# Attention phase of a streaming encoder step: keys' and queries' turns placed apart, sample rows loaded and turned during the prompt, index queries turned one group ahead of their scores

## What was changed

Keys and queries of a tile have steps of their own: queries at head 4 of the tile before, keys after head 1 of the tile before. The sample stage's bias product, its key rows and its query rows become steps inside the sparse prompt tiles 4 to 7 (`LATE_AT`); their loads, and the cached keys and values of the first two items, are issued behind the row load of prompt tile 3 of the sparse attention, in the space of the band attention's keys and values. The sample rows have one buffer per kind in place of two, and the stores of the outputs are issued after the second load of it. In the projection, index queries are turned one group ahead of their scores, the last pair starts at group 93 in place of 91, and VectorE expands a tile's queries after four heads of the tile before, in place of ahead of all its heads.

```diff
 EARLY = 16
-KEYS_AT, PAIRS_AT = 5, (8, 48, 91)
+KEYS_AT, PAIRS_AT = 5, (8, 48, 93)
...
         for at_group, pair in zip(PAIRS_AT, PAIRS):
-            place(at_group, [k for t in pair for k in [("q", t)] + [(t, h) for h in range(IH)]], 4)
+            a, b = pair
+            for j, keys in enumerate(([("q", a)], [(a, h) for h in range(4)], [(a, h) for h in range(4, IH)] + [("q", b)],
+                                      [(b, h) for h in range(4)], [(b, h) for h in range(4, IH)])):
+                place(at_group + j, keys, len(keys))
...
-        def dve_scores(dve, a, t_idx, keys, n):
+        def dve_scores(dve, a, t_idx, keys, n, then=None):
 
             for h in range(IH):
+                if h == 4 and then in tile_no:
+                    dve_expand_q(dve, then)
...
             for pair in PAIRS:
                 a_of = late_acc if pair is PAIRS[-1] else acc
                 for q, t in enumerate(pair):
-                    if t + 1 in tile_no:
-                        dve_expand_q(dve, t + 1)
                     dve.wait_ge(s_acc, n_acc[0])
-                    dve_scores(dve, a_of[q], t, t, P * (t + 1))
+                    dve_scores(dve, a_of[q], t, t, P * (t + 1), t + 1)
...
+LATE_AT = {(1, 4, 6): ("sb", 0), (1, 5, 1): ("sk", 0), (1, 5, 6): ("sq", 0), (1, 6, 6): ("sk", 1), (1, 7, 3): ("sq", 1)}
...
     heads = [(x, t, h) for x in range(2) for t in range(NP) for h in range(H)]
     tiles = [(x, t) for x in range(2) for t in range(NP)]
-    plan = [("prep", 0, 0), ("score", 0), ("score", 1)]
+    plan = [("keys", 0, 0), ("queries", 0, 0), ("score", 0), ("score", 1)]
     for g, (x, t, h) in enumerate(heads):
         n = tiles.index((x, t))
         if h == 4 and n + 1 < len(tiles):
-            plan.append(("prep",) + tiles[n + 1])
+            plan.append(("queries",) + tiles[n + 1])
         plan.append(("turn", g))
         if g + 2 < len(heads):
             plan.append(("score", g + 2))
+        if h == 1 and n + 1 < len(tiles):
+            plan.append(("keys",) + tiles[n + 1])
         if g >= 1:
             plan.append(("value", g - 1))
         if h == 2 and n >= 1:
             plan.append(("out",) + tiles[n - 1])
+        if (x, t, h) in LATE_AT:
+            plan.append(("late",) + LATE_AT[x, t, h])
     plan += [("value", len(heads) - 1), ("out",) + tiles[-1]]
     return heads, plan
...
-        smp = Plan(nc, tag, at_big)
+        smp = Plan(nc, tag, at_first)
         kc = [smp(f"kc{i}", [P, PAST // P, FW], F32) for i in range(2)]
         vc = [smp(f"vc{i}", [P, PAST // P, FW], F32) for i in range(2)]
+        assert smp.at == rel0
         vn = [smp(f"vn{i}", [DEC_S, FW], F32) for i in range(2)]
         kTs = [smp(f"kTs{i}", [P, HT, KS], F32) for i in range(2)]
         bd = [smp(f"bd{i}", [P, 5 * P], F32) for i in range(2)]
-        snT = smp("snT", [P, 2, 2, HT, P], F32)
         late = Plan(nc, tag, at_bias)
-        srow = late("srow", [P, 2, 2, FW], F32)
+        srow = late("srow", [P, 2, FW], F32)
+        snT = late("snT", [P, 2, 2, HT, P], F32)
...
-            for n in range(2, len(tiles)):
-                rows_of(n)
-
-            for dst, c, r0, r1 in outs:
-                sp.dma_start(dst, proj[r0:r1, c:c + FW]).then_inc(s_out, 16)
-            sp.wait_ge(s_t, units[NH - 1][-1][0] + 1)
-            sp.wait_ge(s_o, NH)
-            for h in range(H):
-                sp.dma_start(raw_s[h * DEC_S:(h + 1) * DEC_S, :],
-                             bass.AP(u.tensor, 6 * P * h + FAR + P - DEC_S, [[1, DEC_S], [1, KS - FAR]])).then_inc(s_bias, 16)
-            for x in range(2):
+            def sample_rows(x):
                 for j in range(2):
-                    sp.dma_start(srow[:, x, j, :], proj_v[:, NP, x * N_QKV + (1 - j) * FW:x * N_QKV + (2 - j) * FW]).then_inc(s_sr, 16)
+                    sp.dma_start(srow[:, j, :], proj_v[:, NP, x * N_QKV + (1 - j) * FW:x * N_QKV + (2 - j) * FW]).then_inc(s_sr, 16)
 
             def cached_keys(s):
                 x, b = items[s]
@@ -1742,14 +1745,38 @@
                 if s >= 2:
                     sp.wait_ge(s_o, NH + s - 1)
                 sp.dma_start(vc[s % 2][:], caches[x][1][0, b].rearrange("(k p) h d -> p k (h d)", p=P)).then_inc(s_vc[s % 2], 16)
+
+            def new_values(s):
+                x, b = items[s]
                 r = SEQ + b * DEC_S
                 sp.dma_start(vn[s % 2][:], proj[r:r + DEC_S, x * N_QKV + 2 * FW:x * N_QKV + 3 * FW]).then_inc(s_vc[s % 2], 16)
 
-            cached_keys(0)
-            for s in range(len(items)):
-                if s + 1 < len(items):
-                    cached_keys(s + 1)
+            for n in range(2, len(tiles)):
+                rows_of(n)
+                if n == NP + 3:
+                    sp.wait_ge(s_mx, NP * H)
+                    for h in range(H):
+                        sp.dma_start(raw_s[h * DEC_S:(h + 1) * DEC_S, :],
+                                     bass.AP(u.tensor, 6 * P * h + FAR + P - DEC_S, [[1, DEC_S], [1, KS - FAR]])).then_inc(s_bias, 16)
+                    sample_rows(0)
+                    sp.wait_ge(s_o, NP * H)
+                    sp.wait_ge(s_s, NP * H)
+                    for s in range(2):
+                        cached_keys(s)
+                        cached_values(s)
+            sp.wait_ge(s_mf, misc["sq", 0] + 1)
+            sample_rows(1)
+
+            for dst, c, r0, r1 in outs:
+                sp.dma_start(dst, proj[r0:r1, c:c + FW]).then_inc(s_out, 16)
+            sp.wait_ge(s_o, NH)
+            sp.wait_ge(s_s, NH)
+            new_values(0)
+            new_values(1)
+            for s in range(2, len(items)):
+                cached_keys(s)
                 cached_values(s)
+                new_values(s)
             sp.wait_ge(s_out, 16 * len(outs))
...
-            pool.wait_ge(s_mf, misc[("o", 1, NP - 1)] + 1)
-            for i in range(2):
-                pool.memset(bd[i][:], 0.0).then_inc(s_zero, 1)
+            pool.wait_ge(s_mx, NP * H)
             pool.memset(rep[:], 0.0).then_inc(s_rep, 1)
             pool.wait_ge(s_rep, 1)
             pool.affine_select(out=rep[:], in_=rep[:], compare_op=ALU.not_equal, fill=1.0, base=0,
                                pattern=[[-DEC_S, DEC_B], [0, H], [-1, DEC_S]], channel_multiplier=1).then_inc(s_rep, 1)
+            pool.wait_ge(s_o, NH)
+            pool.wait_ge(s_s, NH)
+            for i in range(2):
+                pool.memset(bd[i][:], 0.0).then_inc(s_zero, 1)
...
-            dve.wait_ge(s_flipped, 3)
-            dve.tensor_copy(bias_s[:, FAR:KS], ps[0][:, 0:KS - FAR]).then_inc(s_be[0], 1)
-            dve.wait_ge(s_be[0], 2)
-            dve.tensor_copy(bias_s[:, 0:FAR], bias_s[:, FAR:FAR + 1].broadcast_to([P, FAR])).then_inc(s_mask, 1)
...
-                if e[0] == "prep":
+                if e[0] == "keys":
+                    x, t = e[1:]
+                    act.wait_ge(s_mf, misc[("k", x, t)] + 1)
+                    act.activation(kT[x][:, :, t * P:(t + 1) * P], pm[:].rearrange("p (f c) -> p f c", c=P), ACT.Copy).then_inc(s_ma, 1)
+                elif e[0] == "queries":
                     x, t = e[1:]
                     n = x * NP + t
-                    act.wait_ge(s_mf, misc[("k", x, t)] + 1)
-                    act.activation(kT[x][:, :, t * P:(t + 1) * P], pm[:].rearrange("p (f c) -> p f c", c=P), ACT.Copy).then_inc(s_ma, 1)
                     act.wait_ge(s_mf, misc[("q", x, t)] + 1)
                     if n >= 2:
                         act.wait_ge(s_s, (n - 1) * H)
@@ -1971,16 +1997,22 @@
                             if e[1] >= 2:
                                 act.wait_ge(s_o, e[1] - 1)
                             act.activation(pT[:, e[1] % 2, b0 * P:(b0 + nb) * P], pt[u % 2][:, 0:nb * P], ACT.Copy).then_inc(s_pt[0], 1)
+                elif e[0] == "late":
+                    m = misc[e[1:]]
+                    act.wait_ge(s_mf, m + 1)
+                    if e[1] == "sb":
+                        act.wait_ge(s_mx, NP * H)
+                        act.activation(bias_s[:, FAR:KS], pm[:, 0:KS - FAR], ACT.Copy).then_inc(s_ma, 1)
+                        act.wait_ge(s_ma, m + 1)
+                        act.activation(bias_s[:, 0:FAR], bias_s[:, FAR:FAR + 1].broadcast_to([P, FAR]), ACT.Copy).then_inc(s_mask, 1)
+                    else:
+                        act.activation(snT[:, e[2], int(e[1] == "sq"), :, :], pm[:].rearrange("p (f c) -> p f c", c=P), ACT.Copy,
+                                       scale=HD ** -0.5 if e[1] == "sq" else 1.0).then_inc(s_ma, 1)
                 elif e[0] == "out":
                     m = misc[("o",) + e[1:]]
                     act.wait_ge(s_mf, m + 1)
                     act.activation(oT_hi[:, e[1] * HT:(e[1] + 1) * HT, e[2] * P:(e[2] + 1) * P],
                                    pm[:].rearrange("p (f c) -> p f c", c=P), ACT.Copy).then_inc(s_ma, 1)
-            for x in range(2):
-                for j in range(2):
```

(45 more changed lines are left out.)

## What the kernel has to compute

```python
def _band_attn_prompt(q, k, v, rel_bias):
    ...
    sc = jnp.einsum('bcqhd,bckhd->bchqk', chunked(q), k_band).astype(jnp.float32) * (d ** -0.5)
    sc = jnp.where(valid[None, :, None, None, :], sc + bias[None, None], -jnp.inf)
    p = jax.nn.softmax(sc, axis=-1).astype(v.dtype)
    o = jnp.einsum('bchqk,bckhd->bcqhd', p, v_band)
...
def _dsa_attend(q, qi, wi, k, v, ki, adm, k_sel):
    isc = jax.nn.relu(jnp.einsum('bqhd,bsd->bqhs', qi, ki).astype(jnp.float32) * (IDX_DIM ** -0.5))
    isc = jnp.einsum('bqhs,bqh->bqs', isc, wi.astype(jnp.float32) * (N_IDX_HEADS ** -0.5))
    isc = jnp.where(adm, isc, -jnp.inf)
    _, idx = lax.top_k(isc, k_sel)
    ...
    sc = jnp.einsum('bqhd,bqkhd->bqhk', q, kg).astype(jnp.float32) * (q.shape[-1] ** -0.5)
    p = jax.nn.softmax(sc, axis=-1).astype(v.dtype)
    return jnp.einsum('bqhk,bqkhd->bqhd', p, vg)
```

## Baseline

| | |
|---|---|
| time, median of 3 runs | 2784.23 us (2777.97 to 2785.0) |
| profiled execution: its time, its span | 2785.24 us, 2783.6 us |
| mean granted TensorE clock, profiled execution | 0.973 of full speed |
| PE (TensorE matmul) busy | 2608.2 us, 94% |
| DVE (VectorE) busy | 1355.5 us, 49% |
| ACT (ScalarE) busy | 986.1 us, 35% |
| POOL (GpSimd) busy | 512.9 us, 18% |

### One profiled run, no edit

How to read it: one execution, slowest core, us unless ns; L and a number is a source line. 1 busy time by engine, 2 the same in 40 slices (tenths; PEclk the granted TensorE clock), 3 DMA queues, 4 the chain that set the end, 5 groups by cost and what they waited for, 6 DMA issues and landing times. The chain is left out here.

```text
span 2783.6 us, 40367 instructions
## 1 busy us (share of the span) xinstructions
PE 2608.2 (94%) x16684; PEld 2332.9 (84%) x16684; DVE 1355.5 (49%) x2437; ACT 986.1 (35%) x1666; POOL 512.9 (18%) x368
## 2 busy tenths in 40 slices
PE   6999999999999999976998989989899999999997
PEld 6999999988878899974776766657799999998886
DVE  6523232335553698985777723323642323233544
ACT  5332323233432323133666532222433232323332
POOL 0233444100001122821000000000043334410000
PEclk9999999999999999988999989999999999999999
DMA  3122221366622121213000334542112222136553
GB/s 121 48 82 73 84 80 63 121 231 209 226 108 63 65 82 48 97 35 123 24 31 24 122 108 154 178 173 85 46 63 82 72 85 80 63 118 233 194 212 121
DMA packets 153109, 294.28 MB, mean 106 GB/s; under 512 B 14032, under 2 KB 90456, under 8 KB 152928
## 3 DMA queue, kind: packets, MB, share of 16 engines
q1 hardware_dynamic: 146688, 268.12, 28.3%
q0 software_dynamic: 6240, 23.59, 2.3%
HBM read 237.26 MB, written 61.78 MB: 107 GB/s over the span
## 5 line engine op out<-in xcount | busy, mean ns | idle before, releaser
L803 DVE TENSOR_TENSOR f_dl<-f_raw_d,f_dh 128x2048 fp32r<-128x2048 f32 x66 | 151.3, 2293 | 274.6 <-ACT f_dh L619 274.6
L619 ACT ACTIVATE f_dh<-f_raw_d 128x2048 fp32r<-128x2048 f32 x66 | 126.5, 1916 | 322.1 <-PE f_pV L151 292.2
L2082 PEld LDWEIGHTS t_po<-t_v,t_pT 128*128 128x128 f32 x1056 | 134.1, 193 | 34.7 <-DVE t_osb L1806 14.3
L569 ACT ACTIVATE f_gh<-f_pX 128x256 f32<-128x256 f32 x120 | 49.3, 411 | 319.5 <-PE f_pX L151 319.5
L1939 ACT ACTIVATE t_sc<-t_sc,t_small 128x640 f32<-128x640 f32 (+8 forms) x136 | 99.9, 735 | 162.9 <-DVE t_small L1867 128.5
L150 PE MATMUL f_pX<-f_xop,f_u_shi 128*128 128x256 f32 x504 | 149.2, 296 | 0.0
L151 PE MATMUL f_pX<-f_xop,f_u_slo 128*128 128x256 f32 x504 | 149.2, 296 | 0.0
L149 PE MATMUL f_pX<-f_xop,f_u_shi 128*128 128x256 f32 x504 | 149.2, 296 | 0.0
L149 PE MATMUL w_pw<-i_hi,r_T_hi 128*128 128x256 f32 (+1 forms) x504 | 145.2, 288 | 2.6 <-PEq L351 2.6
L150 PE MATMUL w_pw<-i_lo,r_T_hi 128*128 128x256 f32 (+1 forms) x504 | 145.5, 289 | 0.0
L151 PE MATMUL w_pw<-i_hi,r_T_lo 128*128 128x256 f32 (+1 forms) x504 | 144.8, 287 | 0.0
(11 more groups left out here) (372 smaller groups left out, 8138.3 us busy)
## 6 DMA issues: line engine op xcount, KB each, us to landing
f_raw_d<-in_ffn_w_down SPq DMA_DIRECT2D x66, 1024.0 KB, 5.0
hid<-f_gh SPq DMA_DIRECT2D x22, 1152.0 KB, 9.0
f_raw_h<-hid SPq DMA_DIRECT2D x66, 384.0 KB, 5.5
f_g_raw<-in_ffn_w_gate SPq DMA_DIRECT2D x21, 1024.0 KB, 5.3
f_u_raw<-in_ffn_w_up SPq DMA_DIRECT2D x21, 1024.0 KB, 6.4
proj<-w_stage POOLq DMA_DIRECT2D x12, 1152.0 KB, 5.6
i_raw<-in_w_in SPq DMA_DIRECT2D x12, 1024.0 KB, 5.1
f_x<-in_x_prompt SPq DMA_DIRECT2D x16, 512.0 KB, 6.8
```

The lines of the kernel that those rows point to most:

```text
L569: act.activation(dst, by_tile(pX[:, c, 0:N[c]]), ACT.Copy).then_inc(s_copy, 1)
L619: act.activation(d_hi[slot(q)][:], raw_d[slot(q)][:], ACT.Copy).then_inc(s_dhi, 1)
L803: dve.tensor_tensor(d_lo[slot(q)][:], raw_d[slot(q)][:], d_hi[slot(q)][:].bitcast(F32), ALU.subtract)
L2082: last = pe.matmul(po[:, h * HD:(h + 1) * HD], pT[:, g % 2, j * P:(j + 1) * P], v[x][:, k0 + j, h * HD:(h + 1) * HD], start=j == 0, stop=j ...
```

## A guess before measuring

The prediction took TensorE, busy 94% of the span, to bound the kernel. Gains of 8 + 15 + 14.5 less 3 made 34.5 us, so 2784.2 becomes about 2750 us, likely range 2738 to 2762.

## Measured

New time over old: 1.0346, so slower.

The kernel became slower: 2879.0 us (2875.46 to 2884.19, 4 runs) against 2784.61 us, a ratio of 1.0346 with a 95% interval of 1.0323 to 1.0369. The profiled execution of after has a span of 2876.1 us, 92.5 more than the 2783.6 of before.

The account below looks back on a forecast made before the run.

Parts of the forecast that it names:

- three gains: Index scores in the projection minus 8 us, prompt attention minus 15, step into the sample stage minus 14.5.
- the cost of the added turns: Sample-stage turns and bias product moved inside the prompt, at full pace: plus about 3 us.
- the third, on the sample stage: Step into the sample stage: 16.7 us between last values and first cached-key turn shrink to about 2, minus 14.5.
- strongest way to be slower: Prompt: 4 MB of cached loads delay row loads, ScalarE copies delay exponentials; 2795 us if gains vanish; slower given 0.03.
- The forecast gain of the projection: Index scores: query expansion after four heads, turn two groups later; scoring and next phase start about 8 us sooner, minus 8.
- The forecast gain of the prompt attention: Band and sparse attention: TensorE's 16.7 us of waits between keys' and queries' turns vanish, minus 15, nearly all on the path.
- the forecast sum: Whole kernel: 8 + 15 + 14.5 - 3 = 34.5 us saved, from 2784.2 to about 2750 us.

## Looking back

### Why the prediction was wrong

The forecast was 2750 us, faster by three gains less the cost of the added turns; measured were 2879.0 us.

**The main cause, which the prediction missed.** The change rewrote the loop that loads the sample stage's caches, and with it dropped the one-item lead of the cached keys: the keys of the next item were queued behind a load of values that waits for TensorE's values product, and TensorE wants these keys right behind that product. In the kernel after TensorE waited 111.2 us for cached keys, 13 times, up to 8.7 us each, where before had no such wait, and the stage grew by 131.4 us, from 204.8 to 336.2. With that order put back alone, the kernel took 2749.45 us, 0.9868 of before; with that order put into the kernel before alone, it took 2919.21 us. With the order kept but a third buffer for the values, so that the wait at the head of the queue ends an item earlier, it took 2749.39 us.

**The step of the prediction that failed** is the third, on the sample stage: "loaded and turned earlier, only the last output's turn remains". It held for the step into the stage, which shrank from 16.7 to 1.7 us, 15.0 against the forecast 14.5. But the prediction followed the loads only up to the first two items and put the stage behind them at no change, without a reason; that term measured plus 131.4 us. Its own strongest way to be slower, the 4 MB of cached keys and values holding up the row loads and extra copies delaying the exponentials, was not what happened: no row load after the first was waited for, and TensorE's waits for exponentials in the prompt were 5.4 us after and 5.0 before.

**The clock was a consequence.** Of the 131.4 us, some 108 are idle time of TensorE; 23.5 are the same work done more slowly: the granted clock of the stage fell from 0.98 to 0.79, between the levels of 2.4 and 1.2 GHz, with an idle stretch of about 8.6 us in 13 of the 16 items, and the turns of cached keys took 421 ns in the median in place of 273. With the lead back it was 0.98 again. The Trainium skill, "TensorE: Matmul & The Clock Gate", section "HAM oscillation — how this bites in real kernels", describes the same pattern, a wait for a load in every step after which each step starts at the low clock; the trace agrees: after the wait that ended at 1653.18 the turns up to 1657.00 ran at a granted clock of 0.50, which is 1.2 GHz, and from 1660.00 to the next wait it was 1.00.

**The forecast gain of the projection, 8 us, was 0.** From its first load to the attention's first load the phase took 424.8 us before and 425.2 after, 426.3 with the keys one item ahead again, and 424.5 with three buffers for values. Scoring of the last pair of tiles, forecast to start about 8 us sooner, started 1.4 us sooner (354.9 us into the phase before, 353.5 after). VectorE did lose the drawn-out expansion of the queries (1.2 us in place of 8.4; of its four steps three had been drawn out, not each, and the second took 0.28 us). But the queries of the last pair are turned two groups later, and it stood idle for 7.3 us before the first head and for 4.8 us before tile 7, where it had been 1.6. And the long step did not go away: before, the first head's product took 5.85 us beside GpSimd's split of the weights; after, the second head's took 6.18 us in place of 1.15 beside the same split, of 4.58 us. The prediction counted that time as saved, and it only changed its victim. TensorE ended its products of this phase 5.6 us sooner (417.1 us into it before, 411.5 after), but the selection behind them, on VectorE, still ends the phase. This part is read from the traces; the new order of the index scores was not run by itself.

**The forecast gain of the prompt attention, 15 us less 3 for the added turns, was 20.8.** TensorE's wait between the turns of a tile's keys and of its queries went from 17.5 to 0.7 us, as forecast. The wait for the scaled outputs fell too, from 8.8 to 4.1 us, which had not been counted, and the added turns and the bias product did not lengthen TensorE's busy time there (326.7 us before, 326.3 after). Turning the keys apart was not run by itself; this part is read from the stage in the two traces.

So the forecast sum, 34.5 us, agrees with the 35.5 us that the kernel gains once the lead is back, but that is luck: it does so only because a gain of 0 in place of 8 and one of 20.8 in place of 12 make up for each other.

### What to carry to other kernels

In a queue that issues in order, a load that waits for its buffer holds back every load behind it: for each load, ask which wait stands ahead of it in the queue, and whether the engine wants it right behind the very work that ends this wait. When a diff moves a load loop, write out for one item in the steady state when each load is issued and when it is wanted, the unchanged-looking loop included. A third buffer on the load that waits and an issue one item earlier are two cures of the same cost; here they were worth the same.

### What the runs showed of the hardware that had not been expected

A step of VectorE with two operands from SBUF, 1.15 us alone, took 6.18 us beside a step of GpSimd: it started at 1193.62, GpSimd's split of the weights ran from 1194.26 to 1198.84, and it ended at 1199.80, 0.96 us after GpSimd's. In the two runs that gave the cached keys their lead or the values a third buffer it took 6.18 and 6.17 us, beside a split of 4.58 and 4.57. In the kernel before, a step with one such operand was drawn out in the same way, 5.85 us in place of the 0.75 that it took on the next, wider tile. The Trainium skill, "SBUF — State Buffer", section "Who interferes with whom", says that a VectorE instruction with two SBUF inputs contends with a GpSimd instruction that reads SBUF, and the section "Summary: rules for kernel authors" of the same page that the second of such a pair to issue fully blocks until the first finishes. The end of the one soon after that of the other agrees with it. But the profile shows VectorE's step as starting 0.64 us ahead of GpSimd's, so which of them issued first is not shown here (spans on GpSimd are rough). No run moved either step by itself, so the overlap as the cause is read from the traces.
